# Two-layer decoder trunk with adaLN: one more expert phase in the adaLN buffer, two adaLN parts and the lane copies moved

**Profiler page.** One profiled execution on the slowest core, in us unless ns is written; L12 is line 12 of the kernel. 1 busy time (PEld: TensorE's weight loads), 2 busy tenths in 40 slices (PEclk: granted clock), 3 DMA queues, 4 the chain that ended last, 5 costly groups with the idle time before them and its releaser, 6 DMA issues.

```text
span 1312.2 us, 17789 instructions
## 1 busy us (share of the span) xinstructions
PE 998.0 (76%) x6388; PEld 545.8 (42%) x6388; DVE 602.6 (46%) x1027; ACT 363.8 (28%) x406; POOL 59.0 (4%) x85
## 2 busy tenths in 40 slices
PE   6999899856756766776769978986676666757767
PEld 4786776413312312331327867843222212213325
DVE  2684747137334424353442697563253343234334
ACT  2203332213222312232223251323132222223232
POOL 0000200000000000000000640020000000000000
PEclk8899989877878968878899998898887788888979
DMA  9939956997899999989999987666989999999991
GB/s 350 313 157 380 358 212 268 421 417 315 356 422 374 372 423 421 415 335 403 420 418 398 409 324 300 262 276 272 421 338 420 423 422 421 423 420 423 422 421 77
DMA packets 88436, 473.11 MB, mean 361 GB/s; under 512 B 11560, under 2 KB 22344, under 8 KB 41544
## 3 DMA queue, kind: packets, MB, share of 16 engines
q1 hardware_dynamic: 87800, 472.29, 89.0%
q10 hardware_dynamic: 592, 0.23, 0.1%
HBM read 565.82 MB, written 1.05 MB: 432 GB/s over the span
## 4 chain that ended last, share of the span: by engine, by line
PE 39%; DMA 36%; DVE 15%; SPq 4%; issue 3%; ACT 2%; DVEq 1%; ACTq 0%
DMA wbuf<-in_moe_w_down 16%; DMA wbuf<-in_moe_w_up 15%; PE ps L1625 10%; PE ps L1661 8%; PE ps L1451 4%; DVE wbuf L1257 3%; DVE wbuf L1260 3%; PE ps L1464 2%; DMA adabuf<-in_ada_w 2%; PE ps L1471 2%; SPq L430 2%; PE ps L1605 2%; SPq L468 2%; DMA wbuf<-in_ada_w 1%; DVE side L851 1%
## 5 line engine op out<-in xcount | busy, mean ns | idle before, releaser
L1625 PE MATMUL ps<-wbuf,rowsum 128*32 128x512 f32 x2368 | 349.3, 750 | 220.6 <-DVE wbuf L1260 218.0
L698 ACT ACTIVATE wbuf<-wbuf 128x2048 f32 x102 | 194.5, 1911 | 467.1 <-DMA wbuf<-in_moe_w_up 230.0
L1625 PEld LDWEIGHTS ps<-wbuf,rowsum 128*32 128x32 f32 x2368 | 96.0, 151 | 469.7 <-DVE wbuf L1260 223.8
L1257 DVE COPY wbuf<-wbuf 128x2048 f32 x102 | 125.0, 1226 | 330.2 <-DMA wbuf<-in_moe_w_up 189.7
L1661 PE MATMUL ps<-wbuf,V 128*32 128x512 f32 x1184 | 152.1, 663 | 42.6 <-DVE wbuf L1260 41.9
L1260 DVE COPY wbuf<-wbuf 128x2048 f32 x102 | 125.2, 1227 | 15.0 <-DVE wbuf L1257 9.8
L1661 PEld LDWEIGHTS ps<-wbuf,V 128*32 128x32 f32 x1184 | 38.6, 120 | 145.8 <-issue 91.1
L1605 PE MATMUL ps<-sg,V 128*128 128x256 f32 x304 | 73.5, 386 | 2.7 <-DVE V L1293 2.7
L1605 PEld LDWEIGHTS ps<-sg,V 128*128 128x128 f32 x304 | 55.3, 191 | 24.9 <-issue 14.5
L1451 PE MATMUL ps<-side,wbuf 128*128 128x256 f32 x256 | 57.6, 390 | 0.8 <-ACT side L618 0.8
L1451 PEld LDWEIGHTS ps<-side,wbuf 128*128 128x128 f32 x256 | 50.2, 197 | 8.0 <-issue 1.0
(11 more groups left out here) (341 smaller groups left out, 984.5 us busy)
## 6 DMA issues: line engine op xcount, KB each, us to landing
wbuf<-in_moe_w_gate SPq DMA_DIRECT2D x152, 1024.0 KB
wbuf<-in_moe_w_down SPq DMA_DIRECT2D x148, 1024.0 KB
wbuf<-in_moe_w_up SPq DMA_DIRECT2D x144, 1024.0 KB
adabuf<-in_ada_w SPq DMA_DIRECT2D x18, 2048.0 KB, 13.5
wbuf<-in_ada_w SPq DMA_DIRECT2D x3, 4096.0 KB, 19.2
wbuf<-in_cm_w SPq DMA_DIRECT2D x8, 1024.0 KB, 12.5
side<-in_moe_w_up SPq DMA_DIRECT2D x8, 1024.0 KB, 11.2
adabuf<-in_fin_ada_w SPq DMA_DIRECT2D x4, 2048.0 KB, 9.9
```

Source lines behind the costliest of these rows:

```text
L698: a.activation(piece(l, i, ph, PIECE), piece(l, i, ph, own), ACT.Copy).then_inc(m.lane1, 1)
L1257: v.tensor_copy(piece(l, i, ph, 2 * PIECE), piece(l, i, ph, own[0])).then_inc(m.lane23, 1)
L1625: last = mm(ps[SLOTS * j:SLOTS * (j + 1), bank, :], xg[:, SLOTS * j:SLOTS * (j + 1), 4 * h + k], piece(l, i, ph, j * PIECE)[:, k * F:(k + ...
```

**Old kernel.**

| What | Value |
|---|---|
| median of 3 executions | 1315.34 us (1312.56 to 1318.64) |
| profiled execution, its own time | 1314.14 us |
| profiled execution, span of the profile | 1312.2 us |
| mean granted TensorE clock | 0.868 |
| PE busy | 998.0 us (76%) |
| DVE busy | 602.6 us (46%) |
| ACT busy | 363.8 us (28%) |
| bytes moved by DMA, mean rate | 473.11 MB, 361 GB/s |
| rate of the full slices | about 421 GB/s |
| chain that ended last | PE 39%, DMA 36%, DVE 15% |

**Reference program.**

```python
def reference(x, c, ...):                       # x (1, 256, 1024), all f32
    c_act = jax.nn.silu(c)
    for i in range(2):
        mod = c_act @ ada_w[i] + ada_b[i]        # ada_w[i]: 1024 x 6144
        sh1, sc1, g1, sh2, sc2, g2 = jnp.split(mod, 6, axis=-1)
        h = modulate(rmsnorm(x, norm1_g[i]), sh1, sc1)
        m = conformer_conv(h, ...) if i == 0 else rglru_block(h, ...)
        x = x + g1[:, None, :] * m
        h = modulate(rmsnorm(x, norm2_g[i]), sh2, sc2)
        x = x + g2[:, None, :] * hier_moe(h, ...)
    fsh, fsc = jnp.split(c_act @ fin_ada_w + fin_ada_b, 2, axis=-1)
    return modulate(rmsnorm(x, fin_g), fsh, fsc)
# hier_moe: the best of 4 groups, in it the best 2 of 8 experts for each token;
# 32 experts, each hid = silu(h @ w_gate) * (h @ w_up); hid @ w_down (1024 -> 512 -> 1024)
```

**Modification.** Five things change. Phase 4 of the first layer's first turn is loaded into `adabuf` (`ASIDE` 1 to 2), once part 6 has been summed out of it. Part 5 is summed by VectorE (`ADA_DVE`), its eight updates taken two at a time before and between the updates of X in the output projection; the load of part 6 no longer waits for the projection. Part 6 is summed by TensorE behind the ranks of the routing, into rows of its own, and its columns are made before the first turn. Part 7 is summed on VectorE after the second turn's phase 2, not beside its phases 4 and 5. In both layers, the second turn's copies between lanes for phase 0 (ScalarE) and phases 0 and 1 (VectorE) are made at the end of the first turn, and ScalarE copies each sorted bank as soon as it is gathered.

```diff
@@ sync: order of the transfers
             ada_load(5)
+            ada_load(6)
             sp.wait_ge(o_mm, DC // 2)
-            ada_load(6)
             guess(0, 2)
             sp.wait_ge(ht_mm, 1)
             guess_aside(0, 3, (3,))
+            sp.wait_ge(ada_used, 2 * 6 + 2)
+            guess_aside(0, 4, range(NSUB))
@@ ScalarE: experts
+                if part is not None:
+                    ada_back(part - 1)
...
                     for ph in range(4):
-                        if not first:
+                        if not first and not (second and ph == 0):
                             repeat(ph)
+                        if second and ph == 2 and part is not None:
+                            ada_back(part, 3)
...
                     if first:
-                        act.wait_ge(m.gath, 9)
+                        act.wait_ge(route_ready, l + 1)
+                        own = own_place(1)
+                        copy_lane(1, 0, own)
                         for b in range(4):
+                            act.wait_ge(m.gath, 6 + b)
                             sorted_tokens(1, b)
-                        if part is not None:
-                            ada(part - 1)
@@ VectorE: out_proj
                 for n in range(DC):
+                    if behind is not None and n in (2, 4, 6):
+                        behind()
                     dve.wait_ge(o_mm, (k * DC + n) // 2 + 1)
...
-            out_proj(0, 2)
+            rows5 = ada_steps(5)
+            take(rows5, 2)
+            out_proj(0, 2, lambda: take(rows5, 2))
@@ VectorE: experts
                     if not first:
-                        for ph in range(4):
+                        for ph in range(2 if second else 0, 4):
                             repeat(ph)
+                            if second and ph == 2 and part is not None:
+                                ada_rows(part)
...
                         v.tensor_copy(dn[:, 512:1024], ps[:, 7, :]).then_inc(m.dnd, 1)
+                        own = own_places(1)
+                        copy_lanes(1, 0, own)
+                        copy_lanes(1, 1, own)
                         dve.wait_ge(m.tables_mm, 2)
...
                         dve.wait_ge(m.xs, 8)
-                        if part is not None:
-                            dve.wait_ge(cols_mm, part)
-                        expert_tokens(1)
+                        expert_tokens(1, at)
                     else:
-                        early = isinstance(i, int) and part is not None
                         repeat(4)
-                        if early:
-                            ada_rows(part, (0,))
                         repeat(5)
-                        if early:
-                            ada_rows(part, (1,))
@@ TensorE
             ada_cols(4)
+            ada_cols(5)
 
             def route(l):
-                ada_sum((5, 13)[l])
+                if l == 1:
+                    ada_sum(13)
...
                 mm(ps[:, 5, P + 2 * NE:P + 3 * NE], ones[:], mask[:, 1, :], start=False, stop=True, **kw).then_inc(rank_mm, 1)
-                ada_cols((5, 13)[l])
+                if l == 0:
+                    ada_sum(6)
+                else:
+                    ada_cols(13)
...
                 last.then_inc(m.gath, 1)
+                if part is not None:
+                    ada_cols(part - 1)
...
+                        if isinstance(i, int) and i == 1 and ph == 2 and part is not None:
+                            ada_cols(part, 3)
...
                         last.then_inc(m.tables_mm, 1)
-                        if part is not None:
-                            pe.wait_ge(m.dna, 2)
-                            pe.wait_ge(m.dnd, 2)
-                            ada(part - 1)
...
-                if part is not None:
-                    ada_cols(part, 5)
-                    pe.wait_ge(cols_ready, part + 1)
@@ constants
-ADA_DVE = (4, 7, 9, 10, 11, 12)
-ASIDE = (1, 2)
+ADA_DVE = (4, 5, 7, 9, 10, 11, 12)
+ASIDE = (2, 2)
```

More of the change, by code:

```diff
@@ L240, in trunk @@
         shift_rows = rowsum
+        rows6 = V[:, 1184:1184 + D]
         s_x = sem("s_x")
@@ L587, in _, with ada_rows @@
             vec(4, 0, dwr[DW_ROWS:2 * DW_ROWS, :], DW_ROWS)
-            def ada_rows(part):
+            def ada_rows(part, bank=6):
                 act.wait_ge(ada_used, 2 * part + 2)
-                a.activation(rowsum[:, :], ps[:, 6:8, :].rearrange("p b n -> p (b n)"), ACT.Copy).then_inc(rows_ready, 1)
+                a.activation(rows6 if part == 6 else rowsum[:, :], ps[:, bank:bank + 2, :].rearrange("p b n -> p (b n)"), ACT.Copy).then_inc(rows_ready, 1)
             def ada_back(part, bank=6):
@@ L686, in experts, with own_place, copy_lane, turn @@
                 act.wait_ge(m.gath, 1)
-                a.activation(xg.rearrange("p s k -> p k s")[:, 0:4, :], ps[:, 6, :].rearrange("p (k s) -> p k s", k=4),
+                a.activation(xg.rearrange("p s k -> p k s")[:, 0:4, :], ps[:, 4, :].rearrange("p (k s) -> p k s", k=4),
                              ACT.Copy).then_inc(m.xg, 1)
                 act.sem_inc(m.dna, 1)
-                def turn(i):
-                    own = 0 if first_turn(i) else act.value_load(tab[0:1, bass.ds(i * NSUB + (1 + TAB + 4 * NB), 1)], min_val=0, max_val=PIECE)
+                if part is not None:
+                    ada_back(part - 1)
+                def own_place(i):
+                    return act.value_load(tab[0:1, bass.ds(i * NSUB + (1 + TAB + 4 * NB), 1)], min_val=0, max_val=PIECE)
+                def copy_lane(i, ph, own):
+                    loaded(act, l, i, ph)
+                    act.nop(nofuse=True)
+                    a.activation(piece(l, i, ph, PIECE), piece(l, i, ph, own), ACT.Copy).then_inc(m.lane1, 1)
+                def turn(i, own=None):
+                    first = isinstance(i, int) and i == 0
+                    second = isinstance(i, int) and i == 1
+                    if not first and not second:
+                        own = own_place(i)
                     def repeat(ph):
[L696 to L700, removed]
+                        copy_lane(i, ph, own)
                     for ph in range(4):
-                        if not first:
+                        if not first and not (second and ph == 0):
                             repeat(ph)
+                        if second and ph == 2 and part is not None:
+                            ada_back(part, 3)
                     act.wait_ge(m.used[1], i + 1)
@@ L719, in turn @@
                     if first:
-                        act.wait_ge(m.gath, 9)
+                        act.wait_ge(route_ready, l + 1)
+                        own = own_place(1)
+                        copy_lane(1, 0, own)
                         for b in range(4):
+                            act.wait_ge(m.gath, 6 + b)
                             sorted_tokens(1, b)
-                        if part is not None:
-                            ada(part - 1)
[L725 to L729, removed]
+                        return own
+                own = turn(0)
                 passes = act.value_load(tab[0:1, 0:1], min_val=MINP, max_val=MAXP)
-                turn(1)
+                turn(1, own)
                 with act.Fori(2, passes) as i:
                     turn(i)
-            ada_rows(5)
+            ada_back(5)
             tokens(0)
-            ada_back(5)
+            ada_rows(6)
             route(0)
@@ L832, in _, with ada_steps @@
                 params(n + 1, i)
-            def ada_rows(part, halves=(0, 1)):
+            def ada_steps(part, halves=(0, 1)):
                 dve.wait_ge(ada_used, 2 * part + halves[0])
-                if part == 11:
-                    dve.wait_ge(cols_mm, part - 1)
                 for h in halves:
@@ L848, in ada_rows @@
                         if h == j == 0:
+                            if part == 11:
+                                dve.wait_ge(cols_mm, part - 1)
                             ins = v.tensor_scalar(acc, w, ck, None, ALU.mult)
@@ L857, in ada_rows, with take @@
                             dve.wait_ge(ada_used, 2 * part + h + 1)
+                        yield
+            def ada_rows(part, halves=(0, 1)):
+                for _ in ada_steps(part, halves):
+                    pass
+            def take(steps, n):
+                for _ in range(n):
+                    next(steps)
             mods = [0]
@@ L884, in norm_out, with out_proj @@
                     v.tensor_tensor(H[:, two, :], X[:, two, :], pairs(rs[:, :]), ALU.mult).then_inc(xn_ready, 1)
-            def out_proj(k, g1_part):
+            def out_proj(k, g1_part, behind=None):
                 for n in range(DC):
+                    if behind is not None and n in (2, 4, 6):
+                        behind()
                     dve.wait_ge(o_mm, (k * DC + n) // 2 + 1)
@@ L1099, in route @@
                 v.tensor_copy(xg.rearrange("p s k -> p k s")[:, 4:8, :],
```

(63 more changed lines are left out.)

**Effect.** The edit saved 0.75% of the run time.

The changed kernel took 1306.21 us (median of 6 executions, 1302.53 to 1307.04) against 1315.01 us for the kernel before on the same chip: ratio 0.9925, 95% interval 0.9908 to 0.9942, faster by 0.75%, or 9.9 us of 1315 by the ratio. The profiled execution spans 1305.3 us against 1312.2, at a mean granted clock of 0.867 against 0.868.

What follows compares the result with a forecast made beforehand. A chain of short dependent steps was taken to bound the kernel where the change acts, transfers later. Gains of 4 + 4 + 5 = 13 us gave 1302 us, range 1293 to 1312 us, with 0.77 for faster by over 0.5%.

Steps and rivals of the forecast that it cites:

- Phase 4 and part 6 earlier, 4 us net of costs on the chain: First layer, first turn's end: earlier loads let phases 5, 0, 1 and 2 land at 259 us instead of 263.
- The second turn's products start 7 us earlier: First turn's end: with part 6's sum and copies ahead, the second turn's products start about 7 us earlier.
- Part 7 between phases 2 and 3 gives 4 us: Second turn: VectorE's part 7 work after the last transfer holds the third turn; moved, it hides behind a transfer: 4 us.
- The second layer gives back 5 of 11 idle us: Second layer: transfers idle 11 us until the second turn frees its first slot; earlier preparation gives back 5 us.
- Costs on the chain of 3.3 us: 1.7 for X, 1.1 for the sum behind the ranks, 0.5 for columns: Chain ahead of the transfers: X updates, part 6's sum and columns cost 3.3 us, already in the 219 us.
- Both expert stages are transfer-bound afterwards, so the lead reaches the end: Expert stages of both layers: transfers set the pace, so the 13 us should reach the end, at 1302 us.
- The prediction's way to end slower: Lead lost at the ring, 3.3 us of costs remain, TensorE clock lower: 1319 us; chance of slower 0.06.

**Why the prediction was right in direction and too high by a third.**

The main cause of the measured outcome: the change gives the queue of weight transfers work in times when it stood idle, and frees VectorE at two places where its steps delayed the release of ring slots behind which those transfers wait. The largest single piece is phase 4. With phase 4 of the first turn put back into the ring, no byte crossed between 200 and 210 us (DMA share 0.00, against 0.85), every later transfer of the second turn landed 6.6 us later, and the kernel took 0.9971 of the time before instead of 0.9925. But the moves of parts 5 and 6 that make room for it cost 4.6 us at the same place. So three gains of similar size are left: 2.0 us in the first layer's second turn, 3.3 from part 7, and 3.0 to 4.2 in the second layer.

The prediction's sum was 4 + 4 + 5 = 13 us; measured were 9.9. Below, times "behind the output products" are counted from the first of the conformer's 64 output products, which all kernels reach at 137 to 139 us. Term by term:

- *Phase 4 and part 6 earlier, 4 us net of costs on the chain.* The mechanism is right, the size is half: 2.0 us. The last transfer of the second turn landed 165.3 us behind the output products, and 167.3 before the change. The prediction let the queue take up the ring 6 us later, behind the third phase (219 us instead of 213), with 10 us of transfers less to make. Measured, it did so 7.4 us later (220.6 us instead of 213.2). Two things make that delay. Phase 4 waited for the second phase's products and phase 5 waits for the third's, 3.5 us later (the products of three phases take 10.54 us), so phase 4 outside the ring is worth 6.6 us and not 10. And the moves of parts 5 and 6 cost 4.6 us: with phase 4 alone put back, and again with the preparation and part 7 put back as well, the last transfer landed at 171.9 us. The prediction had 3.3 us for these costs; what it lacked is in the logits, below.
- *The second turn's products start 7 us earlier.* Wrong, without harm to the sum. Counted from the conformer's output products they start 3.8 us earlier (123.2 against 127.0 us). The step missed a new wait: VectorE copies lanes of phase 1 before it makes the tokens, and that phase landed only at 254.2 us. With phase 4 back in the ring, phase 1 landed later and the start moved with it, to 129.8 us. That the first layer gains nothing from the early preparation is shown: with the copies and sorted tokens put back behind the first turn in both layers, the stretch from the conformer's output products to the fourth turn took 234.43 us, against 234.50 with them early. The transfers are full from 230 to 310 us and set that stretch.
- *Part 7 between phases 2 and 3 gives 4 us.* Right. Put back beside phases 4 and 5 it costs 3.3 us at the third turn, 3.7 at the fourth and 3.2 by the ratios (0.9949 against 0.9925, with intervals that overlap).
- *The second layer gives back 5 of 11 idle us.* Mis-sized: 3.0 to 4.2 us. Its expert stage took 447.3 us before, 447.0 with the preparation put back, and 443.1 to 444.3 in the five profiles that keep it early. Here too the start waits for the landing of phase 1: VectorE copies it at 894.73 us and the products start at 902.06. They start 4.7 us earlier behind the gather than before, and between 900 and 920 us 4.3 us of idle time are filled.
- *Costs on the chain of 3.3 us: 1.7 for X, 1.1 for the sum behind the ranks, 0.5 for columns.* Too low: the gather behind the ranks starts 4.1 us later behind the output products (61.7 against 57.6), and the parts came out otherwise. The last update of X came only 0.9 us later, since the first steps fitted into earlier gaps; the sum behind the ranks cost 1.0 us. The largest cost, 2.2 us, has no term in the sum: the logits took 7.01 us instead of 4.78. With part 5 gone to VectorE, TensorE did sixteen products of one column each in 3.55 us where it had summed part 5 in 3.64 us; the granted clock of 174 to 182 us was 0.68 instead of 1.00, and 0.50 in the eight microseconds after, which is the lower level of 1.2 GHz. Four wide products put in there kept it at 1.00 until 182 us and brought the logits to 5.51 us. The Trainium skill, "TensorE: Matmul & The Clock Gate", section "What's actually happening", says that the throttled state is the default and that activity releases it. The 1.00 and 0.50 of these rows agree with its two levels of 2.4 and 1.2 GHz.
- *Both expert stages are transfer-bound afterwards, so the lead reaches the end.* Right only in part. At the third turn the lead was 182.9 - 177.8 = 5.1 us, close to the sum of the 2.0 and the 3.3 us above. With 3.0 to 4.2 us of the second layer this makes 8.1 to 9.3, and the ratios of the two measurements show 9.9 and 10.4. But in the light turns from 400 to 440 us the transfers are not full (share 0.85 before, 0.77 and 0.86 in two profiles of the changed kernel): there TensorE, at whatever clock it is granted, sets the pace, and a lead can be gained or lost.

The clock also blurs the account at the fourth turn. There the lead was 243.70 - 234.50 = 9.2 us, and 4.1 of them came inside the third turn, in which the profile before had this stage and the changed kernel a clock of 0.96 and 0.95 and a DMA share of 0.87:

```profile
310.00:350.00 40.00, 30.39 (x194) 12.02 (x187) 20.70 (x23) 10.91 (x9) 0.00 (x0) 0.74 0.72 280
```

Such a lead need not last. The changed kernel with the four wide products came to the fourth turn 2.6 us later than without them, at a clock of 0.87, and was level again at the second layer's gather. The three parts taken back one by one cost 6.7 + 0.1 + 3.3 = 10.1 us at the third turn and together 9.7, so there they add up; at the fourth turn they cost 10.2 and 11.9.

Whether the change or the execution sets those clocks was not separated. From the output products to the second layer's gather the kernel before took 705.9 us in its one profile, and the changed kernel 702.4 and 699.6 us in two: what the first layer gains by its end is known only as 3.5 to 6.4 us. So the three gains and the measured 9.9 us fit within what one program varies, and no closer.

The prediction's way to end slower was that the lead is lost at the ring while the costs stay, with 1319 us. It did not come about. The costs without the lead are what is left when phase 4, the preparation and part 7 are all taken back: the third turn starts 4.6 us later than before the change, and the ratio is 1.0008 (0.9986 to 1.0031).

**What to carry to other kernels.**

Look for stretches in which the transfers stand idle ahead of a stage that they bound, and give them something to do that needs no ring slot; here this was worth 6.6 us, less 4.6 us for making the room, and the shortening of a chain within the full stretch nothing. Read the gain where the transfers land, and count what makes it possible against it. Before a step is moved ahead of another, ask which transfer it waits for: lane copies put ahead of the tokens made the start of a turn wait for a phase that the start itself doesn't need. A lead gained in a transfer-bound stretch should be followed through every later stretch and read at more than one moment, for here the turns with few loads were paced by TensorE, and a lead of 9.2 us at one moment was 5.1 us a turn earlier.

**What the runs showed of the hardware that was not expected.**

That handing a 3.6 us sum from TensorE to VectorE slows the products behind it. In the 8 us ahead of the logits TensorE was busy for 6.29 us with the sum in it, at a granted clock of 1.00, and for 6.21 us without it and with sixteen narrow products in its place, at 0.68; the same 32 products of the logits then took 4.78 and 7.01 us. All six profiles with part 5 on VectorE and no extra products showed exactly 7.01 us, so this repeats, unlike the clock in the expert turns, where the same program had 0.74 in one execution and 0.87 in another over the same 40 us.
